# Second attention layer: order of the first maxima, dealing of the value blocks, paired maxima, place of the norm weights

### What is the reference?

```python
def diff_attention(q, k, v, cos, sin, lam_q1, lam_k1, lam_q2, lam_k2, subln_g, lambda_init):
    # 8 heads; q and k are two halves of 64 each, rotary on both; v has 128 columns a head
    ...
    def block(start, q1b, q2b):
        mask = chunk_causal_mask(start, s)
        p1 = masked_softmax(jnp.einsum('bhqd,bhkd->bhqk', q1b, k1) * scale, mask)
        p2 = masked_softmax(jnp.einsum('bhqd,bhkd->bhqk', q2b, k2) * scale, mask)
        a = p1 - lam * p2
        return jnp.einsum('bhqk,bhkd->bhqd', a.astype(v.dtype), v)
    o = sweep_query_blocks(block, (q1, q2))
    return rms_norm(o, subln_g) * (1.0 - lambda_init)      # norm over the 128 columns of a head
...
h = h + from_heads(out_c) @ w_out_odd
h = h + moe_swiglu(rms_norm(h, ffn_norm_g), w_router, w_gu_moe, w_down_moe)
```

### What does the change do?

- The first head's maxima and exponentials come ahead of the split of the first output tile (`T_OUT1`), on ACT and on DVE; ACT also splits tile `T_IN1 + 11` before it copies the first half of the values out. DVE's split of `T_OUT1` moves into the first turn of the loop over heads.
- The 16 value pieces are dealt 4, 4, then 3, 3, 2 before; 3, 2, 1, then 3, 3, 4 after. Four `keep_warm` matmuls ahead of the first transposes are gone.
- One reduction takes the maximum of both maps: two for each head in place of four.
- The weights of the head norm, as a column `sub_gain` with the factor `1 - lambda_init` in it, are multiplied in when the transposed head is copied out of PSUM. POOL's three operations for each of the first six heads become one; DVE's for the last two lose one operand. The weights come in as a 33rd row of `gain_rows`.

```diff
         wr = sb("wr", [P, KB, N_EXP])
-        to_512 = sb("to_512", [P, 32])
+        sub_gain = sb("sub_gain", [P, 32])
         raw = [sb(f"raw{i}", [P, 2048]) for i in range(RAW)]
...
         RSTD = {MIX0: 1, FFN0: 3, MIX1: 4, FFN1: 5 + C_HEADS, FINAL: 6 + C_HEADS}
         LAST = N_FULL
         T_LAST = T_FFN + 6 * N_FULL - 2
-        V1_PIECES = (3, 3, 2)
+        V1_PIECES = (3, 3, 4)
 
         PT_BANK, OUT_BANK = 4, 5
...
             act.dma_start(small_g[:, 0:B_QL], a["q_norm_b"][0:1, :].to_broadcast([P, B_QL])).then_inc(s_small, 16)
             act.dma_start(small_g[:, B_QL:B_QL + B_KVL],
                           a["kv_norm_b"][0:1, :].to_broadcast([P, B_KVL])).then_inc(s_small, 16)
-            act.dma_start(g_sub, a["subln_g"][0:1, :].to_broadcast([P, C_DV])).then_inc(s_small, 16)
+            act.dma_start(gain_rows[4 * KB:4 * KB + 1, :], a["subln_g"][0:1, :]).then_inc(s_rows, 16)
             with nc.allow_non_contiguous_dma(reason="256 positions, the router's short rows"):
                 act.dma_start(pos_i[:], a["positions"].rearrange("a (t p) -> p (a t)", p=P)).then_inc(s_pos, 16)
                 act.dma_start(wr[:], a["w_router"][0].rearrange("(k p) n -> p k n", p=P)).then_inc(s_wr_in, 16)
...
             heads_hi("qC", qC[0], 4)
             upto(T_IN1 + 10)
             heads_hi("kC", kC[0], 4)
+            upto(T_IN1 + 11)
+            exponentials(UNITS0)
             act.wait_ge(s_used, T_IN1 + 10)
             act.wait_ge(s_rstd, RSTD[MIX1])
             for t in range(TT):
                 copy_out(("in1", 4, t), vC[:, t, 0:CH], scale=scale_of(MIX1, t))
             upto(T_OUT1)
-            exponentials(UNITS0)
             for i in range(C_HEADS + 1):
                 u = UNITS0 + i
                 if u + 1 < UNITS:
...
                         copy_out(("in1", 5, t), vC[:, t, CH:2 * CH], scale=scale_of(MIX1, t))
                 if 3 <= i < C_HEADS:
                     act.wait_ge(s_of, u + 1)
-                    nc.scalar.activation(xhi[:, i - 3, :], headT_bank(i - 3), ACT.Copy).then_inc(c_hi, 1)
+                    nc.scalar.activation(xhi[:, i - 3, :], headT_bank(i - 3), ACT.Copy, scale=sub_gain[:, 0:1]).then_inc(c_hi, 1)
                 if i == 1:
                     upto(T_OUT1 + 1)
                 if i:
...
                 if hd >= C_HEADS - 2:
                     continue
                 pool.wait_ge(s_rstd, RSTD[MIX1] + 1 + hd)
-                for t in range(TT):
-                    head = xn[:, t, hd * C_DV:(hd + 1) * C_DV]
-                    col = SUBLN + C_HEADS * t + hd
-                    step(pool.tensor_scalar(head, head, rstd[:, col:col + 1], None, ALU.mult))
-                settle()
                 heads = xn[:, :, hd * C_DV:(hd + 1) * C_DV]
-                pool.tensor_tensor(heads, heads, spread(g_sub, [P, TT, C_DV], 1), ALU.mult).then_inc(s_sub, 1)
+                roots = rstd[:, SUBLN + hd:SUBLN + hd + C_HEADS + 1:C_HEADS]
+                pool.tensor_tensor(heads, heads, spread(roots, [P, TT, C_DV], 2), ALU.mult).then_inc(s_sub, 1)
             rsqrt(5 + C_HEADS, 2 * FFN1, 2)
 
             def pick():
...
                     dve.tensor_tensor(part, part, bank((stage, c, t)), ALU.add).then_inc(s_res, 1)
 
             dve.wait_ge(s_gfull, 1)
+            dve.tensor_scalar(sub_gain[:, 0:1], ps[:, 0, 4 * KB:4 * KB + 1], 1.0 - LAMBDA_INIT, None, ALU.mult)
             dve.tensor_copy(gT[:], ps[:, 0, 0:4 * KB]).then_inc(s_gT, 1)
             left_lo(0, (0, 1))
             upto(0)
...
             dve.wait_ge(s_hiT, 6)
             dve.tensor_tensor(llo[:, 2, :], bank("lat1")[:, 0:S], lhi[:, 2, :].bitcast(F), ALU.subtract).then_inc(s_loT, 1)
 
-            step(dve.tensor_scalar(g_sub, g_sub, 1.0 - LAMBDA_INIT, None, ALU.mult))
             dve.wait_ge(s_lam_in, 64)
             for i in range(2):
                 last = dve.tensor_tensor_reduce(out=lam_in[:, 2 * i, :], in0=lam_in[:, 2 * i, :], in1=lam_in[:, 2 * i + 1, :],
...
                                                       in1=bias[:, u, n - 1::-1], scale=1.0, scalar=LOWEST,
                                                       op0=ALU.add, op1=ALU.max, accum_out=mx[:, u, t:t + 1]))
                 maps = 1 if u < UNITS0 else 2
-                for m in range(maps if u >= A_HEADS else 0):
-                    for t, (c0, c1) in enumerate(((0, 128), (128, 384))):
-                        col = 2 * m + t
-                        step(dve.reduce_max(mx[:, u, col:col + 1], ps[:, 2 * (u % 2) + m, c0:c1], AX.X))
+                b = 2 * (u % 2)
+                for t, (c0, c1) in enumerate(((0, 128), (128, 384)) if u >= A_HEADS else ()):
+                    if maps == 1:
+                        step(dve.reduce_max(mx[:, u, t:t + 1], ps[:, b, c0:c1], AX.X))
+                    else:
+                        step(dve.reduce_max(mx[:, u, t:t + 3:2], ps[:, b:b + 2, c0:c1], AX.X))
                 settle()
                 scale = 1.0 if u < A_HEADS else B_SCALE if u < UNITS0 else C_SCALE
                 dve.tensor_scalar(nmx[:, u, 0:2 * maps], mx[:, u, 0:2 * maps], -scale, None, ALU.mult).then_inc(s_nm, 1)
...
                 dve.wait_ge(s_diff, u - UNITS0 + 1)
 
             maxima(UNITS0)
-            upto(T_OUT1)
             maxima(UNITS0 + 1)
             difference(UNITS0)
             for i in range(C_HEADS + 1):
...
                     maxima(u + 2)
                 if u + 1 < UNITS:
                     difference(u + 1)
-                if i == 1:
-                    upto(T_OUT1 + 1)
+                if i < 2:
+                    upto(T_OUT1 + i)
                 if u < UNITS:
                     if i >= 3:
                         dve.wait_ge(c_hi, i - 2)
...
                     dve.tensor_copy(xn[:, :, i * C_DV:(i + 1) * C_DV],
                                     ps[:, OUT_BANK, 0:2 * C_DV].rearrange("p (t d) -> p t d", t=TT)).then_inc(s_mix, 1)
                     if i >= 3:
-                        dve.tensor_tensor(xlo[:, i - 3, :], headT_bank(i - 3), xhi[:, i - 3, :].bitcast(F),
-                                          ALU.subtract).then_inc(c_lo, 1)
+                        dve.scalar_tensor_tensor(xlo[:, i - 3, :], headT_bank(i - 3), sub_gain[:, 0:1],
+                                                 xhi[:, i - 3, :].bitcast(F), ALU.mult, ALU.subtract).then_inc(c_lo, 1)
                 if 0 <= i - 1 < C_HEADS:
                     dve.wait_ge(s_sqc, i)
                     mean(SUBLN + i - 1, TT, C_DV, C_HEADS).then_inc(s_ms, 1)
...
                 for t in range(TT):
                     head = xn[:, t, hd * C_DV:(hd + 1) * C_DV]
                     col = SUBLN + C_HEADS * t + hd
-                    last = dve.scalar_tensor_tensor(head, head, rstd[:, col:col + 1], g_sub, ALU.mult, ALU.mult)
+                    last = dve.tensor_scalar(head, head, rstd[:, col:col + 1], None, ALU.mult)
                 last.then_inc(s_sub_last, 1)
             for hd in range(C_HEADS - 3, C_HEADS):
                 dve.wait_ge(c_hi, hd + 1)
-                dve.tensor_tensor(xlo[:, hd, :], headT_bank(hd), xhi[:, hd, :].bitcast(F), ALU.subtract).then_inc(c_lo, 1)
+                dve.scalar_tensor_tensor(xlo[:, hd, :], headT_bank(hd), sub_gain[:, 0:1], xhi[:, hd, :].bitcast(F),
+                                         ALU.mult, ALU.subtract).then_inc(c_lo, 1)
                 if hd == C_HEADS - 3:
                     upto(T_OUT1 + 2)
             upto(T_MOE)
...
                     last.then_inc(s_used, 1)
 
             pe.wait_ge(s_consts, 16)
-            pe.wait_ge(s_rows, 32)
-            pe.transpose(ps[:, 0, 0:4 * KB], gain_rows[:, :], ident[0:4 * KB, 0:4 * KB]).then_inc(s_gfull, 1)
+            pe.wait_ge(s_rows, 48)
+            pe.transpose(ps[:, 0, 0:4 * KB + 1], gain_rows[:, :], ident[0:4 * KB + 1, 0:4 * KB + 1]).then_inc(s_gfull, 1)
             pe.wait_ge(s_x, 16 * TT)
             left_operand(0, h)
             pe.wait_ge(s_fr, 1)
...
             pe.wait_ge(s_qkhi, 12)
             for g in range(4):
                 wait_free(pe, ("kC", g))
-            v1_pieces(4)
+            v1_pieces(3)
             all_read(before_units1, (2, 3))
             scores(UNITS0 + 1)
-            v1_pieces(4)
+            v1_pieces(2)
             for u in range(UNITS0, UNITS):
                 i = u - UNITS0
                 if u + 2 < UNITS:
                     scores(u + 2)
-                if i >= 3 or i == 0:
-                    if i:
-                        pe.wait_ge(s_pT, u)
-                    keep_warm(2 if i else 4, PT_BANK)
+                if i == 0:
+                    v1_pieces(1)
+                if i >= 3:
+                    pe.wait_ge(s_pT, u)
+                    keep_warm(2, PT_BANK)
                 if i:
                     pe.wait_ge(s_pT, u)
                 pe.wait_ge(s_diff, i + 1)
```

More of the change, by code:

```diff
@@ L107, in build @@
         h = sb("h", [P, TT, D])
-        gain_rows = sb("gain_rows", [4 * KB, P])
+        gain_rows = sb("gain_rows", [4 * KB + 1, P])
```

(5 more changed lines are left out.)

### Where does the old version spend its time?

One profiled execution on the slowest core, in us unless ns is written; L12 is line 12 of the kernel. 1 busy time (PEld: TensorE's weight loads), 2 busy tenths in 40 slices (PEclk: granted clock), 3 DMA queues, 4 the chain that ended last, 5 costly groups with the idle time before them and its releaser, 6 DMA issues.

```text
span 1443.9 us, 18459 instructions
## 1 busy us (share of the span) xinstructions
PE 1411.2 (98%) x6655; PEld 1161.3 (80%) x6655; DVE 1151.6 (80%) x1030; ACT 945.3 (65%) x831; POOL 65.8 (5%) x92
## 2 busy tenths in 40 slices
PE   7999999999989999999999999999999999999997
PEld 6867888887867788888888888888888888888885
DVE  5566455567696799898888888888888888888996
ACT  5654534344465677777777777777777777777775
POOL 0400100000031000000000000000000000001000
PEclk9999999999999999999999999999999999999999
DMA  9603655555426689999999999999999999999993
GB/s 337 234 1 117 234 174 182 196 178 172 146 89 234 247 304 361 363 382 384 365 387 384 366 371 407 362 363 404 372 365 388 382 374 374 398 353 387 422 385 118
DMA packets 127005, 435.39 MB, mean 302 GB/s; under 512 B 9040, under 2 KB 13552, under 8 KB 112624
## 3 DMA queue, kind: packets, MB, share of 16 engines
q1 hardware_dynamic: 119504, 419.33, 77.6%
q0 software_dynamic: 3200, 11.54, 2.0%
q10 hardware_dynamic: 4256, 3.92, 0.9%
HBM read 426.89 MB, written 7.87 MB: 301 GB/s over the span
## 4 chain that ended last, share of the span: by engine, by line
PE 84%; issue 8%; DVE 4%; ACT 2%; DMA 1%; POOL 0%; POOLq 0%; SPq 0%; DVEq 0%; ACTq 0%
PE ps L1675 77%; PE ps L2129 2%; PE ps L1689 1%; DVE wlo L1549 1%; DVE wlo L1010 1%; PE ps L1854 1%; DMA raw<-w_in_even 1%; ACT whi L505 1%; PE ps L1705 1%; DMA outputs<-y_f 1%; PE ps L1818 0%; PE ps L1846 0%; PE ps L2136 0%; POOL share L988 0%; DVE mx L1147 0%
## 5 line engine op out<-in xcount | busy, mean ns | idle before, releaser
L1549 DVE TENSOR_TENSOR wlo<-raw,whi 128x2048 fp32r<-128x2048 f32 x330 | 750.6, 2290 | 102.9 <-ACT whi L785 102.1
L785 ACT ACTIVATE whi<-raw 128x2048 fp32r<-128x2048 f32 x330 | 630.2, 1917 | 203.4 <-PE ps L1675 196.5
L1675 PE MATMUL ps<-whi,xghi 128*128 128x512 f32 x896 | 354.9, 396 | 2.9 <-DVE wlo L1549 2.9
L1675 PE MATMUL ps<-whi,xglo 128*128 128x512 f32 x896 | 350.0, 391 | 0.0
L1675 PE MATMUL ps<-wlo,xghi 128*128 128x512 f32 x896 | 349.6, 390 | 0.0
L1675 PEld LDWEIGHTS ps<-whi,xghi 128*128 128x128 f32 x896 | 168.6, 188 | 42.7 <-DVE wlo L1549 9.4
L1675 PEld LDWEIGHTS ps<-whi,xglo 128*128 128x128 f32 x896 | 168.5, 188 | 36.2
L1675 PEld LDWEIGHTS ps<-wlo,xghi 128*128 128x128 f32 x896 | 168.8, 188 | 33.4
L1675 PE MATMUL ps<-whi,hehi 128*128 128x512 f32 x448 | 176.2, 393 | 0.1
L1675 PE MATMUL ps<-whi,helo 128*128 128x512 f32 x448 | 174.5, 389 | 0.0
L1675 PE MATMUL ps<-wlo,hehi 128*128 128x512 f32 x448 | 174.4, 389 | 0.0
(11 more groups left out here) (299 smaller groups left out, 1145.0 us busy)
## 6 DMA issues: line engine op xcount, KB each, us to landing
raw<-w_gu_moe SPq DMA_DIRECT2D x221, 1024.0 KB, 7.1
raw<-w_down_moe SPq DMA_DIRECT2D x112, 1024.0 KB, 7.1
raw<-w_gu_dense SPq DMA_DIRECT2D x22, 1024.0 KB, 5.0
raw<-w_in_odd SPq DMA_DIRECT2D x12, 1024.0 KB, 5.0
raw<-w_down_dense SPq DMA_DIRECT2D x11, 1024.0 KB, 5.0
raw<-w_in_even SPq DMA_DIRECT2D x6, 1024.0 KB, 14.3
raw<-w_out_even SPq DMA_DIRECT2D x4, 1024.0 KB, 7.4
raw<-w_out_odd SPq DMA_DIRECT2D x4, 1024.0 KB, 5.4
```

The lines of the kernel that those rows point to most:

```text
L785: nc.scalar.activation(whi[n % SPLIT][:, :], src[:, :], ACT.Copy).then_inc(s_hi, 1)
L1549: dve.tensor_tensor(wlo[n % SPLIT][:, :], src[:, :], whi[n % SPLIT][:, :].bitcast(F), ALU.subtract).then_inc(s_lo, 1)
L1675: last = pe.matmul(out, left[l], right[r], start=start and i == 0, stop=stop and i == 2)
```

### What were the times without the change?

| | us |
|---|---|
| median of 3 runs | 1443.77 (1442.35 to 1445.72) |
| the profiled execution, its own time | 1445.71 |
| span of the profiled execution | 1443.9 |
| PE busy in the span | 1411.2 |
| DVE busy | 1151.6 |
| ACT busy | 945.3 |
| POOL busy | 65.8 |

### What did the forecast say?

DVE was taken to set the pace to about the fifth head, PE from then on; 2.9 us for earlier maxima and 1.4 us for reductions gave 4 to 5 us, nearly all kept: 1439.4 us, range 1437.0 to 1442.8.

### What happened to the run time?

Change in run time: -0.18%.

| | before | after |
|---|---|---|
| median of 20 runs each, us | 1443.66 (1442.35 to 1445.72) | 1441.16 (1439.95 to 1442.52) |
| ratio, 95% interval | | 0.9982 (0.9976 to 0.9989) |
| the profiled execution, its own time, us | 1445.71 | 1442.52 |
| its span, us | 1443.9 | 1440.7 |
| DVE busy, us | 1151.6 | 1148.9 |

The account below looks back on a forecast made before the run.

Parts of the forecast that it names:

- the case that it held likeliest: Whole kernel: faster by over 0.2%, chance 0.69; within 0.2% had 0.26, slower 0.05.
- The main cause of the gain: First heads: DVE sets the pace; splitting earlier on ACT and moving DVE's split starts the first transposes 5 us earlier.
- PE's share in it: Attention heads: PE's work stays except 1.14 us of warming matmuls; of these and some 6 us of waits, at most 7 go.
- Half as many reductions, 1.4 us: Heads on DVE: four reductions took 1.15 us; halving them saves 0.2 us for each head, counted as 1.4 us.
- The first term: First heads: DVE's earlier maxima for the second head, net of the moved split, gain 2.9 us.
- The second term: Heads on DVE: half as many reductions gain 1.4 us.
- The norm weights on POOL and DVE lie off the path: Heads: moving the norm weights' multiplication on these engines does not touch the critical path; no time was counted for it.
- The strongest way to the other side: First heads: DVE's moved split and extra pieces delay output copies; PE waits about its gain plus one split, ending near 1446.

### Why was the prediction right in its direction and range, and where it was wrong?

The prediction named 1439.4 us within 1437.0 to 1442.8; 1441.16 us was measured. Of its 4 to 5 us of gain 2.5 were left, so the case that it held likeliest, faster by over 0.2%, was just missed (0.18%). The outcome has two causes: the heads of the second attention layer took 4.9 us less, 4.1 of them by the new dealing and because ACT and DVE split the last value tile earlier and DVE no longer splits an output tile between the first two heads' maxima; and the start of the kernel took about 2 us more, because PE's first transpose had to wait for the row of norm weights.

**The main cause of the gain: right.** The prediction said that from the first head on DVE sets the pace, since the split of the last value tile comes late and a second split stands between the first two heads' maxima, and that moving both lets the first transposes start 5 us earlier. They started at 399.8 us in place of 404.0, although the stage began 0.6 to 0.7 us later. From the last rotary transpose to the last half of the output projection the time fell from 58.8 to 53.9 us, 4.9 us. The landmarks ahead of them came as forecast too: DVE's first maxima ended at 392.0 (forecast 391.5), the second head's began at 396.6 (396). The kernel before with the new order and dealing alone had 4.1 of the 4.9 us and took 1440.06 us, 4.0 less than the kernel before beside it (interval 2.3 to 5.1). The listed waits of PE in this stretch fell from 5.3 to 2.3 us, and 1.14 us of warming matmuls went.

**PE's share in it: not in the sum.** The prediction used PE's own work only as a ceiling, at most 7 us to go, and counted the value pieces that move behind the transposes as given back; its sum has no term for the dealing. With the new order but PE's old dealing and its warming matmuls, 1.6 of the 4.9 us were lost again (1443.03 us): once DVE is early, what PE does ahead of the first transposes sets their time. Dealing and warming matmuls were not taken apart.

**Half as many reductions, 1.4 us: too much.** Four reductions for each head took 1.15 us and two take 1.01, so the saving is 0.14 us for a head and not 0.2, 1.1 us over eight heads, and part of it falls where PE is the bound. With the order undone, the paired maxima and the moved norm weights together shortened the heads by 0.7 us; on top of the order by 0.8 us.

So the forecast for the heads, 2.9 us for the order and 1.4 us for the reductions, came near the 4.9 us partly by luck. The first term does not quite follow from the prediction's own figures (401.02 less 396 less 2.29 is 2.7). If the parts add up, the order gave about 2.5 us (4.9 less 1.6 less 0.8, an estimate: the order was not run without the dealing). The second term was too large, and the 1.6 us of the dealing and the warming matmuls, which the sum left out, more than made up for it.

**"The norm weights on POOL and DVE lie off the path": the step that failed.** In the heads it holds only for POOL, whose operations got shorter. Multiplying the weights in while the transposed head is copied out lengthened ACT's copy from 0.39 to 0.48 us and DVE's subtraction behind it from 0.41 to 0.47 us, and PE waits for that pair in the later heads. Its waits for the subtraction rose from 0.6 to 1.1 us, and with the old order to 1.4 us. Its waits for differences just before fell at the same time, so how much of the rise the weights cost is open; the gains of 0.7 and 0.8 us above are net of it.

The larger failure lies at the start. The weights now come in as a row of the gains, and the kernel's first transpose waits for all of that tile. The prediction took no term for the start of the kernel. In the changed kernel the row landed at 10.0 us, the first transpose started at 10.1 us in place of 7.1 to 7.2, and the transposes of the first layer's latent columns, which end the start-up, at 36.8 in place of 34.3 (36.1 in an execution of the kernel before whose first weight products ran at half clock). The kernel before with this start alone took 1445.67 us, 1.95 more than the kernel before beside it (interval 0.3 to 3.0). The changed kernel with the row sent right behind the other gains, ahead of two transfers of 128 and 64 KB, took 1439.06 us, 2.1 less than the changed kernel and 5.0 less than before: with that one line moved, the forecast of 4 to 5 us holds as a number.

So the sum that measured out is 4.9 us less in the heads and 2.0 to 2.2 us more at the start, 2.7 to 2.9 for a measured 2.5. Behind it little changes: from the first to the last hidden transpose of the experts every profile has 915.3 to 915.5 us. In the stretch between, from the output projection to the first hidden transpose, single profiles differ by up to 2.5 us, as told at the end.

**The strongest way to the other side** was said to be the moved split and the extra pieces holding back the first heads' copies. It did not happen: after the change no wait of PE in the heads is longer than 0.6 us.

### What carries over to other kernels?

A tile that many consumers wait for as a whole is a poor place to park one more small input: the smallest transfer of the queue, 0.5 KB, held up the first instruction of PE and gave back 2 us of 5. When an operand moves to another tile or semaphore, look at everyone who waits on that semaphore, at the other end of the program too, and put its transfer ahead of the larger ones that nobody needs yet. And when one engine is relieved, check at once what the next one does ahead of the same point: a third of the gain in the heads, 1.6 of 4.9 us, was lost again when PE's old dealing and its warming matmuls were put back.

### What did the runs show of the hardware?

A small transfer is not a short one: the 0.5 KB row took 6.16 us from its issue at 3.85 us to its landing. The same row issued 1.6 us earlier, ahead of the two broadcasts of 128 and 64 KB, let the transpose start 2.5 us earlier. The page "DMA: Bandwidth & Descriptors" of the Trainium skill says, in its section "Issuing engines are not separate DMA queues", that transfers from all issuing engines run on the same 16 DMA engines and interleave. The trace fits that as far as this row goes: from 3.85 to 10 us, while the row was under way, the 16 engines were busy throughout (334 GB/s), with the inputs and the first weight tiles of SyncE in flight. No run here separates this from the row's place behind the two broadcasts.

One profile is not the median, even of a steady kernel. In the first profile of before PE's first nine weight products ran at 1.2 GHz (granted clock 0.50) after an idle time of 2.06 us; in the second, after 0.78 us, none did (1.00), and the start-up was 1.8 us shorter. In the experts' first tiles PE waits 2.8 to 2.9 us for a split in every profile, and what the granted clock (the column behind PE's busy time and its count) does then differs from one execution to the next. First before, then the second profile of before, then the changed kernel:

```profile
480.00:484.00 4.00, 1.27 (x6) 1.00 0.95 345
484.00:488.00 4.00, 3.87 (x12) 0.69 0.80 272
488.00:492.00 4.00, 4.00 (x18) 0.89 1.01 366
```

```profile
480.00:484.00 4.00, 1.66 (x7) 1.00 0.83 311
484.00:488.00 4.00, 3.93 (x17) 1.00 0.99 342
488.00:492.00 4.00, 4.00 (x21) 1.00 1.01 416
```

```profile
480.00:484.00 4.00, 4.00 (x10) 0.50 0.85 282
484.00:488.00 4.00, 4.00 (x16) 0.78 0.99 370
488.00:492.00 4.00, 4.00 (x21) 1.00 0.51 166
```

From the output projection's last half to the first hidden transpose the three took 61.4, 60.2 and 62.6 us. The kernel before alone differs by 1.2 us between its two profiles. The changed kernel with the row sent earlier took 62.6 us, so both profiles with the whole change are the longest here; the four other kernels took 61.4 to 61.5. But both of those executions were also long for their kernels: 1442.52 us with a median of 1441.16, and 1440.33 with 1439.06. So whether the change makes the long course likelier is not shown, and none of it is charged to the change. Whether filling that wait with work for PE would keep the clock up was not tried.
